# Reordering VectorE's steps on the last token tile of a decoder-step kernel, with two subtractions given to GpSimd

## The edit

- The low parts of the last piece of `w_out` and of tile 1's mixed rows are formed by GpSimd instead of VectorE, announced by a new semaphore `s_plo`. On VectorE the two residual additions of tile 0 now stand inside the last softmax, behind its maximum.
- In the last tile the four additions of the sample rows (8 partitions each) are one of 128 partitions; the PSUM area they read is set to zero ahead of the products. Four of the six table columns go from VectorE to ScalarE, and the other two to the tile before. The residual addition stands at the front of `gain_mult(0)`, `one_hots` behind `logits_out(t - 1)`, and `h_high` ahead of `gain_mult(1)`.
- The store of the last `h_t` is issued ahead of the gate and up weights of expert 1.
- `keep_busy(16)` is `keep_busy(11)`.

```diff
             sp.wait_ge(s_pj, 4)
             load_down(0, 1, 1, s_wd[1])
-            sp.wait_ge(s_x1s, 1)
+            sp.wait_ge(s_oq, 1)
...
-            sp.wait_ge(s_oq, 2)
+            sp.wait_ge(s_oq, 3)
...
+            store_h(T_P - 1)
             sp.wait_ge(s_op, 2 * T_P)
             load_gate_up(0, 1, 1, s_wg[1])
-            store_h(T_P - 1)
...
             def out_half(t, h):
                 if h == 0:
                     pe.wait_ge(s_mh, t + 1)
-                    pe.wait_ge(s_mlo, t + 1)
+                    if t == 1:
+                        pe.wait_ge(s_plo, 2)
+                    else:
+                        pe.wait_ge(s_mlo, t)
...
-                pe.wait_ge(s_wlo, N_WI + n + 1)
+                if n < N_WO - 1:
+                    pe.wait_ge(s_wlo, N_WI + n + 1)
+                else:
+                    pe.wait_ge(s_plo, 1)
...
             pe.wait_ge(s_rv, 3)
+            pe.wait_ge(s_tc, 1)
             table_part(psZ[0], 0, T_A, True, False)
-            keep_busy(16)
+            keep_busy(11)
...
+            def columns(a, b):
+                for k in range(2):
+                    one = one_e[:, k, a:b, :]
+                    nc.scalar.activation(rhs_t[:, k, a:b, 0:NE], one, ACT.Copy, scale=cst[:, C_PR:C_PR + 1])
+                    last = nc.scalar.activation(rhs_t[:, k, a:b, 2 * NE:3 * NE], one, ACT.Copy, scale=float(k))
+                last.then_inc(s_tc, 1)
...
                     square2(t)
+                    if t == T_P - 2:
+                        act.wait_ge(s_rv, 1)
+                        columns(0, T_A)
...
-            def softmax(t, g):
+            def softmax(t, g, between=None):
...
                 step(nc.vector.tensor_reduce(mx, s_t[g][:, :, s0:], AX, ALU.max))
+                if between:
+                    between()
                 step(tt(mx2, mx2, sink, ALU.max))
...
+                nc.vector.memset(psS[:, 512:768], 0.0).then_inc(s_sv, 1)
...
                 for k in range(2):
-                    if b < T:
-                        ts(rhs_t[:, k, t, 0:NE], one_e[:, k, t, :], cst[:, C_PR:C_PR + 1], None, ALU.mult)
-                        ts(rhs_t[:, k, t, 2 * NE:3 * NE], one_e[:, k, t, :], float(k), None, ALU.mult)
                     tt(rhs_t[:, k, t, NE:2 * NE], one_e[:, k, t, :],
...
-                for j in range(4):
-                    r = slice(32 * j, 32 * j + N_SAMPLE)
-                    last = tt(xq_t[r, :], xq_t[r, :], psS[r, 512:768], ALU.add)
-                last.then_inc(s_x1s, 1)
+                tt(xq_t[:], xq_t[:], psS[:, 512:768], ALU.add).then_inc(s_oq, 1)
...
                     rank_of(0, T_A, psS)
                     sample_sums()
-                    table_columns(0, T_A)
-                    residual(t, 0)
...
                 if last:
+                    residual(t, 0)
                     gain_mult(0)
                     pairs_out(t - 1)
-                    one_hots(0, T_A, s_rv)
                     sample_columns()
                     logits_out(t - 1)
+                    one_hots(0, T_A, s_rv)
                     logits_out(T_P)
                     h_sample()
                 residual(t, 1)
                 if last:
+                    h_high()
                     gain_mult(1)
-                    h_high()
                     logits_out(t)
                 else:
                     pairs_out(t - 1)
                     if t == 5:
                         sample_values_out()
+                    elif early:
+                        table_columns(0, T_A)
                     h_rows(t)
...
             split_out(4)
-            split_out(5)
-            softmax(e, 1)
-            m_lo(1)
-            residual(0, 0)
-            residual(0, 1)
+            softmax(e, 1, lambda: (residual(0, 0), residual(0, 1)))
             gm_out(e)
...
+            last_piece = N_WO - 1
+            pool.wait_ge(s_whi, N_WI + N_WO)
+            ptt(wo_piece(wo_lo, last_piece), wo_raw(last_piece), wo_piece(wo_hi, last_piece).bitcast(F32), ALU.subtract)\
+                .then_inc(s_plo, 1)
+            pool.wait_ge(s_mh, 2)
+            ptt(mT_lo[1][:], m_t[1][:], mT_hi[1][:].bitcast(F32), ALU.subtract).then_inc(s_plo, 1)
             h_scale(0)
```

More of the change, by code:

```diff
@@ L415, in build @@
         s_mlo = sem("s_mlo")
+        s_plo = sem("s_plo")
         s_op = sem("s_op")
@@ L480, in build @@
         s_xs = sem("s_xs")
-        s_x1s = sem("s_x1s")
         s_dg = sem("s_dg")
@@ L1193, in t_h_sample @@
             def t_h_sample():
-                pe.wait_ge(s_x1s, 1)
+                pe.wait_ge(s_oq, 1)
                 pe.wait_ge(s_hTa, T_P - 1)
@@ L1292, in _ @@
             counts(psO, T_A, T, False, T - T_A + 1).then_inc(s_rp, 1)
-            pe.wait_ge(s_tc, 1)
+            pe.wait_ge(s_tc, 2)
             pe.wait_ge(s_rv, 5)
@@ L1642, in square_sample @@
             def square_sample():
-                act.wait_ge(s_x1s, 1)
+                act.wait_ge(s_oq, 1)
                 act.wait_ge(s_sq2, T_P - 1)
@@ L1746, in _ @@
             act.wait_ge(s_rv, 4)
[L1747 to L1751, removed]
+            columns(T_A, T)
             def g_hi(e):
@@ L2165, in sample_rows_out @@
                 dve.wait_ge(s_mix, 16 * T_P)
-                cp(mix_t[:, ATT:D].rearrange("p (j q) -> p j q", j=NG // 2)[:, :, 0:N_SAMPLE],
-                   psS[:, 512:512 + 4 * N_SAMPLE].rearrange("p (j b) -> p j b", b=N_SAMPLE)).then_inc(s_sv, 1)
+                step(cp(mix_t[:, ATT:D].rearrange("p (j q) -> p j q", j=NG // 2)[:, :, 0:N_SAMPLE],
+                   psS[:, 512:512 + 4 * N_SAMPLE].rearrange("p (j b) -> p j b", b=N_SAMPLE)))
+                nc.vector.memset(psS[:, 512:768], 0.0).then_inc(s_sv, 1)
             red = nc.vector.tensor_reduce
@@ L2310, in h_sample @@
                 dve.wait_ge(s_r2, T_P)
-                dve.wait_ge(s_x1s, 1)
+                dve.wait_ge(s_oq, 1)
                 stt(out=hq_t[:].rearrange("p (c q) -> p q c", c=DC), in0=xq_t[:].rearrange("p (q c) -> p q c", c=DC),
@@ L2648, in _ @@
                 h_scale(t)
-            pool.wait_ge(s_oq, 1)
+            pool.wait_ge(s_oq, 2)
             rsqrt(small[:, 10 + T_P:11 + T_P], small[:, 20 + T_P:21 + T_P], small[:, 30 + T_P:31 + T_P], s_r2)
```

## The computation

```python
def reference(...):
    ...
        xp = xp + jnp.concatenate([att, gm], axis=-1) @ w_out[l]
        xp = xp + hier_moe(rmsnorm(xp, norm_ffn_g[l]), *moe_args)
    ...
        xs = xs + jnp.concatenate([att, gm], axis=-1) @ w_out[l]
        xs = xs + hier_moe(rmsnorm(xs, norm_ffn_g[l]), *moe_args)
    ...

def hier_moe(h, w_rg, b_rg, w_re, b_re, w_gate, w_up, w_down):
    ...
    g_idx = jnp.argmax(g_logits, axis=-1)
    ...
    top_w, top_i = lax.top_k(e_prob, TOP_K)
    ...
    for e in range(N_EXPERTS):
        hid = jax.nn.silu(t @ w_gate[e]) * (t @ w_up[e])
        y = y + combine[:, e:e + 1] * (hid @ w_down[e]).astype(jnp.float32)
```

## The kernel as it stood

| what | value |
|---|---|
| time, median of 3 runs | 724.18 us (724.13 to 724.35) |
| the profiled execution's own time | 724.47 us |
| span of the profile | 722.7 us |
| PE (TensorE matmul) busy | 697.6 us, 97% of the span |
| DVE (VectorE) busy | 558.1 us, 77% |
| ACT (ScalarE) busy | 451.1 us, 62% |
| POOL (GpSimd) busy | 147.8 us, 20% |
| PE busy, 250.00 to 257.50 us | 5.73 of 7.50 us |
| PE busy, 362 to 374 us | 10.94 of 12.00 us |
| PE busy, 374 to 390 us (the bridge to the experts) | 13.22 of 16.00 us |

### One profiled run, no edit

One profiled execution on the slowest core, in us unless ns is written; L12 is line 12 of the kernel. 1 busy time (PEld: TensorE's weight loads), 2 busy tenths in 40 slices (PEclk: granted clock), 3 DMA queues, 4 the chain that ended last, 5 costly groups with the idle time before them and its releaser, 6 DMA issues.

```text
span 722.7 us, 11989 instructions
## 1 busy us (share of the span) xinstructions
PE 697.6 (97%) x3850; PEld 546.1 (76%) x3850; DVE 558.1 (77%) x880; ACT 451.1 (62%) x708; POOL 147.8 (20%) x154
## 2 busy tenths in 40 slices
PE   7899999999999999999988999999999999999995
PEld 3677877777778778777777888888888888888842
DVE  5865866866858885364866999999999999999866
ACT  6555354453465643223133898888988888898745
POOL 1110010110110111000013233333333333331113
PEclk9999999999999999999999999999999999999998
DMA  9992930330311627546437999999999999998758
GB/s 349 272 303 68 209 88 0 87 87 0 87 59 66 235 93 285 208 148 186 124 133 270 417 410 405 401 394 378 397 387 388 381 401 394 372 402 332 260 206 343
DMA packets 80922, 181.10 MB, mean 251 GB/s; under 512 B 41720, under 2 KB 45984, under 8 KB 72696
## 3 DMA queue, kind: packets, MB, share of 16 engines
q1 hardware_dynamic: 71384, 163.12, 62.4%
q0 software_dynamic: 9216, 16.93, 6.2%
q10 hardware_dynamic: 288, 0.62, 0.3%
HBM read 162.89 MB, written 34.39 MB: 273 GB/s over the span
## 4 chain that ended last, share of the span: by engine, by line
PE 58%; issue 32%; DMA 3%; DVE 3%; POOL 2%; ACT 1%; SPq 0%; POOLq 0%; DVEq 0%
PE psZ L1329 25%; PE psS L1356 12%; PE psZ L1066 10%; PE psT L817 4%; DMA yy<-y_d 1%; DMA wi_raw<-w_in 1%; PE psOG L817 1%; PE psZ L1277 1%; POOL st L2619 1%; PE psOG L1185 1%; PE psT L1148 1%; PE psS L1048 1%; POOL st L2618 1%; DMA xg<-h_d,idx_src 0%; PE psZ L1347 0%
## 5 line engine op out<-in xcount | busy, mean ns | idle before, releaser
L2290 DVE TENSOR_TENSOR wg_lo<-wg,wg_hi 128x1024 fp32r<-128x1024 f32 x128 | 150.6, 1218 | 3.0 <-ACT wg_hi L1465 2.9
L1465 ACT ACTIVATE wg_hi<-wg 128x1024 fp32r<-128x1024 f32 x128 | 128.8, 1063 | 6.0 <-DVE small L2449 3.3
L1329 PE MATMUL psZ<-wg_hi,xg_hi 128*128 128x512 f32 x256 | 103.0, 402 | 0.6 <-ACT xg_hi L1465 0.6
L1329 PE MATMUL psZ<-wg_hi,xg_lo 128*128 128x512 f32 x256 | 100.6, 393 | 0.0
L1329 PE MATMUL psZ<-wg_lo,xg_hi 128*128 128x512 f32 x256 | 100.5, 393 | 0.0
L881 PE MATMUL psZ<-wi_hi,xT_hi 128*128 128x512 f32 (+1 forms) x256 | 96.6, 377 | 1.8 <-DVE wi_lo L1886 1.6
L881 PE MATMUL psZ<-wi_lo,xT_hi 128*128 128x512 f32 (+1 forms) x256 | 93.6, 365 | 0.0
L881 PE MATMUL psZ<-wi_hi,xT_lo 128*128 128x512 f32 (+1 forms) x256 | 93.5, 365 | 0.0
L2665 POOL DMA_INDIRECT y_d<-y_t,idx_dst x32 | 50.9, 1590 | 187.7 <-ACT y_t L1465 187.7
L2477 DVE TENSOR_TENSOR wd_lo<-wd,wd_hi 128x2048 fp32r<-128x2048 f32 x31 | 71.1, 2292 | 21.3 <-ACT wd_hi L1465 21.3
L2661 POOL DMA_INDIRECT xg<-h_d,idx_src x32 | 57.5, 1798 | 25.6 <-issue 15.1
(11 more groups left out here) (332 smaller groups left out, 1315.8 us busy)
## 6 DMA issues: line engine op xcount, KB each, us to landing
wg<-w_gate SPq DMA_DIRECT2D x32, 1024.0 KB
wg<-w_up SPq DMA_DIRECT2D x32, 1024.0 KB
wd<-w_down SPq DMA_DIRECT2D x32, 1024.0 KB, 12.2
y_d<-wo_stage SPq DMA_DIRECT2D x1, 4608.0 KB
wi_raw<-w_in SPq DMA_DIRECT2D x4, 1024.0 KB, 14.9
x_t<-x_rows SPq DMA_DIRECT2D x8, 512.0 KB, 4.6
mix_d<-mix_t SPq DMA_DIRECT2D x8, 512.0 KB, 3.0
m_t<-mix_d SPq DMA_DIRECT2D x8, 512.0 KB, 3.8
```

What stands on the lines that cost most here:

```text
L1329: last = nc.tensor.matmul(psZ[z][:], a[:, c, :], w, start=(n == 0), stop=(n == 3 * DC - 1))
L1465: return nc.scalar.activation(out, in_, ACT.Copy)
L2290: tt(wg_lo[k][:, :, c, :], wg[k][:, :, c, :], wg_hi[p][:].bitcast(F32), ALU.subtract).then_inc(s_wgl, 1)
```

## Measured

The kernel needs nearly the same time, 0.25% less.

The changed kernel took 723.07 us (median of 12 runs, 721.07 to 726.16) against 724.32 us (median of 12, 723.6 to 725.56) of the kernel before it: a ratio of 0.9975, 95% interval 0.9964 to 0.9985. It is faster, by 1.3 us by the medians and 1.8 us by the ratio, where 3.7 us had been forecast; 723.07 lies above the range. Timed again beside other kernels, the unchanged pair gave 0.9978 (0.9962 to 0.9994) and 0.9960 (0.9946 to 0.9975).

A forecast was written before the change was run, and what follows sets the result against it. TensorE was taken to bound the kernel, with gains only where it waits on the chain: 1.3 + 1.7 + 1.0 - 0.3 = 3.7 us, giving 720.4 us, range 719.0 to 722.6.

The forecast's parts named there:

- First place: Where stage 2 begins: TensorE's wait for VectorE shrinks with both subtractions on GpSimd and residuals inside the softmax; 1.3 us.
- Second place: Before the seventh tile's router products: TensorE's 1.71 us idle behind VectorE's sample additions and table columns vanishes; 1.7 us.
- Third place: In the bridge: fillers hold back the rank products, for which VectorE waits 1.06 us; eleven fillers gain about 1.0 us.
- 0.3 us of contention: At the first gather: expert 1's gate and up weights now load beside it; a charge of 0.3 us.
- Everything behind the gather is paced by TensorE and shifts along: From the gather to the end: the earlier gather moves all later work equally; no gain or loss of its own.

The follow-up runs named there:

- without the GpSimd part: Changed kernel with both wide subtractions back on VectorE and tile 0's residuals back behind the softmax; median 722.60 us, ratio 0.9967.
- the forced order: Changed kernel with GpSimd's first wide subtraction also waiting for VectorE's low part of the last piece but one; 722.61 us, ratio 0.9960.

## Afterwards

### Why the prediction came out wrong

Main cause of the measured gain: TensorE's waits in one stretch, from the last score products (of the last prompt tile's attention, near 245 us) to the first expert product (near 388 us), are 2.90 us shorter (143.88 us before, 140.98 after, means of three traces each). The forecast of 3.7 us failed in two ways. The sum for this stretch was 0.8 us too high. And it took the rest of the kernel to stay as it was, while the start, which no changed instruction touches, and the part behind the first expert product vary with the execution, over three traces of a kernel by 0.7 to 1.7 us: in the six traced executions the last score products came 0.76 us later with the change and the part behind the first expert product took 0.32 us longer, which leaves 1.8 us of the 2.9 (724.77 us before, 722.96 after, means of the three).

The last score products came between 245.0 and 246.5 us in three traces of the kernel before, between 245.4 and 247.1 in three of the changed one, and at 247.4 in the changed kernel with the two subtractions back on VectorE. In all eleven traces the whole difference was there at the score products of the first prompt tile (43.5 to 46.0 us); the way from there was 201.4 to 201.6 us. A third timing of the pair gave 0.9960, which is 2.9 us, the whole of it. How the starts fell in the untraced runs can't be seen, so that they explain the rest of the first 12 runs is inferred, not shown; shown is that both kernels have the spread and that the stretch itself repeats to 0.2 us for the changed kernel and 0.5 for the one before.

Step by step:

- First place, TensorE's wait at the beginning of stage 2, forecast at 1.3 us: right in cause and nearly in size, 1.17 us (17.97 to 16.80 us from the last score products through the first half of tile 1). GpSimd took 2.38 us for a wide subtraction where VectorE was not in its way, against VectorE's 1.22, which is 1.95 times as long. The Trainium skill (GPSIMD Engine Reference, Engine selection) has a factor of about two for two-input work; the trace agrees. What the step overlooked is that the two engines keep each other out: GpSimd took 2.85 to 3.42 us when VectorE had begun first, and VectorE 3.24 and 3.17 us when GpSimd had, and then only 0.4 to 0.5 us of the 1.17 were left. The Trainium skill (SBUF — State Buffer, Who interferes with whom) says that a VectorE instruction with two SBUF inputs contends with a GpSimd instruction that reads SBUF, and that the one issued second is blocked until the first is done; the traces agree in both orders. GpSimd began first in none of the changed kernel's three traces, and with GpSimd made to go second the time was the changed kernel's, 722.6 against 722.4 us: nothing points to this as the main cause of the miss, though a part of some tenths can't be excluded.
- Second place, the 1.71 us ahead of the seventh tile's router products, forecast at 1.7 us: that wait went entirely. But half a microsecond was given back on the way there, which the sum put at nothing. About 0.4 us of it is the zeroing of the PSUM area that the single sample addition needs: TensorE waited 0.68 us there, and 0.28 us with the zeroing taken out. The rest, 0.2 us, stands at tile 2's first router sum. It belongs to the work moved to GpSimd and the residual additions moved into the softmax: the kernel before with these alone has it too, and the changed kernel without them doesn't. Net 1.20 us (99.49 to 98.29, from the first half of tile 1 to the router products).
- Third place, the filler products ahead of the first gather (five of sixteen taken out), forecast at 1.0 us, less 0.3 us of contention: the mechanism did not hold. The 1.06 us were read from an execution in which TensorE had 1.2 GHz through the fillers (granted clock 0.50). Of the three traces of the kernel before, this is the only one in which the index that tells the gather its rows came late enough to set the gather (it began 0.91 us behind the index), and even there the landing of the last h store stood 0.3 us behind it, so fewer fillers alone had no more than that to gain. In two more traces of the kernel before, sixteen fillers at 2.4 GHz cost nothing, the rank products came 14.9 us behind the router products, as after the change, and the store set the gather: it landed 8.1 and 8.3 us after its issue behind 2 MB of weights, and the gather began 0.29 us later. What gained in the bridge is the store's new place: 3.0 us to land, and the gather 0.67 us earlier relative to the router products (20.40 to 19.73). With the store put back alone the gather fell back to 20.24 us, in one trace; the times, 723.8 us, did not resolve it. The gathered rows then came 0.16 us later, beside the weights, where 0.3 us had been charged. Net 0.5 us, near the 0.7 of the sum, for another reason: luck.
- "Everything behind the gather is paced by TensorE and shifts along": from the first expert product to the end the traces show 333.3 to 334.0 us before and 333.3 to 335.0 after. TensorE's wait for the last gathered rows at the end alone varied from nothing to 1.04 us in the kernel before and from 0.20 to 0.63 us in the changed one. Three traces of each can't tell whether the 0.3 us between the means belong to the change.
- The unspoken step: that what lies ahead of the change stays where one trace put it. It failed: the spread was put at nothing without a reason. A trace of either kernel can be 1.5 us later at the start, and the forecast's range, 719.0 to 722.6 us, allowed for no such spread.

So the steps together should have read 1.2 + 1.2 + 0.5 = 2.9 us in place of 3.7, and the time 721.3 us (724.2 - 2.9) where starts and expert stages are alike.

### What to carry to other kernels

Before a wait is priced, ask which of several releasers comes last in more than one execution: in the first trace of the kernel before, the index was ready at 381.88 us and the store landed at 382.19 us; in the two others the store came 1.6 to 1.8 us behind the index. Removing one of the two would have left the other. Put a store that a later gather needs ahead of bulk loads in the same queue. When work goes to GpSimd, compare not just its duration but which VectorE instruction it will meet, and order the two so that the one on the path goes first; and charge the helper steps (a zeroing, a later softmax) to the engine that waits for them. A gain of 3 us in a kernel whose start moves by 1.5 us from one execution to the next is better read from marks inside several traces than from a dozen times.

### What the runs showed of the hardware

- The same first instructions gave starts that differ from one execution to the next: TensorE's first products with a weight piece began between 7.08 and 9.10 us over eleven traces (7.43, 7.08 and 8.20 in the kernel before), the score products of the first prompt tile between 43.5 and 46.0 us, and the last score products 201.4 to 201.6 us behind those in all eleven.
- Two wide subtractions with both inputs in SBUF, on VectorE and GpSimd at once, run one after the other: VectorE's 1.22 us became 3.24, or GpSimd's 2.38 became 3.42, by which began first; a lead of 0.1 us decided it.
- The granted clock fell to 0.50 through the fillers in one of three executions of the same program, with the same busy time ahead of it (2.39 of 3.00 us): 5.22 us for what else takes 3.80. The changed kernel had such a dip too (0.64 from 373 to 376 us in its first trace; eleven fillers in 3.98 us against 2.69), and there it delayed nothing: the rank products came 14.92 us behind the router products as without it.
- Where the last h store came last, the first gather began 0.29 to 0.30 us behind its landing, in four traces of three kernels.
- The first gather began 1.3 us behind the index in the changed kernel, but 0.9 us behind it without the GpSimd part and with the forced order, the store having landed about 4 us before in all of them. What this 0.4 us is was not found.
